# The recurrence of a hybrid attention, HGRN2 and expert block: operands made further ahead, heads started earlier, separate state sums, one scan

### What does this kernel compute?

```python
def hgrn2_chunkwise(q, f_logit, i, lower_bound):
    ...
    f = lb + (1.0 - lb) * jax.nn.sigmoid(f_logit.astype(jnp.float32))
    log_f = jnp.log(f)
    key = 1.0 - f
    qf = jax.nn.silu(q.astype(jnp.float32)) * (dk ** -0.5)
    ...
    def step(state, inp):
        qc, kc, vc, gc = inp
        cum = jnp.cumsum(gc, axis=-2)
        o_inter = jnp.einsum('bhtk,bhkv->bhtv', qc * jnp.exp(cum), state)
        diff = cum[:, :, :, None, :] - cum[:, :, None, :, :]
        decay = jnp.exp(jnp.where(causal[:, :, None], diff, -jnp.inf))
        attn = jnp.einsum('bhtk,bhsk,bhtsk->bhts', qc, kc, decay)
        o_intra = jnp.einsum('bhts,bhsv->bhtv', attn, vc)
        last = cum[:, :, -1:, :]
        state = (jnp.exp(last[:, :, 0, :])[..., None] * state
                 + jnp.einsum('bhsk,bhsv->bhkv', kc * jnp.exp(last - cum), vc))
        return state, o_inter + o_intra
    ...

def reference(...):
    ...
    for layer in range(DEPTH):          # DEPTH = 1
        h = h + token_mixer(rms_norm(h, ...), ...)   # w_in projection, dilated attention on half the width,
                                                     # hgrn2_chunkwise (4 heads of 128) on the other half, w_out
        h = h + expert_ffn(rms_norm(h, ...), ...)    # 32 experts, top 4
    return rms_norm(h, final_norm_w)
```

### What does the change do?

ACT and DVE make an operand two levels before the step that reads it, instead of one; the first operand of the next head is begun at step 8 instead of step 9, with its second operand in `second` at step 9. The running state sums are written into a buffer of their own in the still unused "va" region for the first three heads. The cumulated sum is one scan over all eight blocks, with a multiplier array `restart` that is 0 at the first token of each block and 1 elsewhere and that GpSimd fills once. GpSimd keeps the differences of levels 2 to 7, as before.

```diff
--- before.py
+++ after.py
@@ -194,7 +194,8 @@
         KT = RT[:, 5120:6144]
         QD = RT[:, 6144:7168]
         A = RT[:, 7168:8192]
-        SA = X[1]
+        SA = [words("va")[:, 0:1024]] * (GH_N - 1) + [X[1]]
+        restart = words("va")[:, 2048:3072]
         XH = [halves_of(words(kind)[:, at:at + 1024], "p (m s) -> p m s", m=2) for kind in ("ka", "qa") for at in (1024, 3072)]
 
         RB = RP[:, region["fh"]:region["ih"] + 4096]
@@ -708,6 +709,10 @@
             pool.wait_ge(consts_in, 16 * N_CONST)
             pool.tensor_copy(masks[:, :, :].rearrange("p l t -> p (l t)"), masks_f).then_inc(ones_set, 1)
             pool.tensor_tensor(ident16[:, :], ident[:, :], ident[:, :], ALU.mult).then_inc(ones_set, 1)
+            pool.wait_ge(lrow_sum, 3)
+            pool.memset(restart, 1.0).then_inc(ones_set, 1)
+            pool.wait_ge(ones_set, 5)
+            pool.memset(restart.rearrange("p (b t) -> p b t", b=TT)[:, :, 0:1], 0.0).then_inc(ones_set, 1)
 
             def difference(hd, m):
                 d = DE[m % 2]
@@ -926,22 +931,29 @@
                 decay(hd, 1)
                 split_hi(hd, 0)
 
+            def second(hd):
+                decay(hd, 2)
+                split_hi(hd, 1)
+
             def step(s):
                 hd, j = divmod(s, STEPS)
                 if s == 0:
                     head_start(0)
-                if j <= 5:
-                    decay(hd, j + 2)
-                    split_hi(hd, j + 1)
-                if j == 7:
+                    second(0)
+                if j <= 4:
+                    decay(hd, j + 3)
+                    split_hi(hd, j + 2)
+                if j == 6:
                     act.activation(dl[:, :], C.rearrange("p (b t) -> p b t", b=TT)[:, :, P - 1], ACT.Exp).then_inc(h_e, 1)
                     act.wait_ge(h_x, 9 * hd + 7)
                     act.activation(DE[0], C, ACT.Exp).then_inc(h_e, 1)
                 if j == 8:
                     act.wait_ge(h_step, PLACE[s] + 1)
                     act.activation(KT, pair(PLACE[s] % 2), ACT.Copy).then_inc(h_act_out, 1)
+                    if hd + 1 < GH_N:
+                        head_start(hd + 1)
                 if j == 9 and hd + 1 < GH_N:
-                    head_start(hd + 1)
+                    second(hd + 1)
                 if j == 10:
                     act.wait_ge(h_step, PLACE[s] + 1)
                     act.activation(A, pair(PLACE[s] % 2), ACT.Square).then_inc(h_sq, 1)
@@ -1230,8 +1242,6 @@
 
                 if m < 8:
                     dve.wait_ge(h_e, exp_at(hd, m))
-                    if hd and m == 1:
-                        dve.wait_ge(h_step, PLACE[STEPS * (hd - 1) + 10] + 1)
                     if hd or m >= 2:
                         dve.wait_ge(x_lo, LEVELS * hd + max(m - 1, 0))
                 if m < LEVELS:
@@ -1242,7 +1252,11 @@
                     link(dve.tensor_tensor(xl, el, kl, ALU.mult))
                     dve.tensor_tensor(xr, er, qr, ALU.mult).then_inc(h_x, 1)
                 elif m == 7:
-                    dve.tensor_tensor(X[1], DE[1], FH[:, hd, :], ALU.mult).then_inc(h_x, 1)
+                    if hd:
+                        dve.wait_ge(h_step, PLACE[STEPS * (hd - 1) + 10] + 1)
+                    else:
+                        dve.wait_ge(lrow_out, 16)
+                    dve.tensor_tensor(SA[hd], DE[1], FH[:, hd, :], ALU.mult).then_inc(h_x, 1)
                 else:
                     dve.wait_ge(h_e, EXPS * hd + EXPS)
                     dve.tensor_tensor(QD, DE[0], QH[:, hd, :], ALU.mult).then_inc(h_x, 1)
@@ -1256,25 +1270,27 @@
                 dve.tensor_copy(lbt[:, 0, :], lb[:, :]).then_inc(h_f, 1)
                 dve.wait_ge(h_g, hd + 1)
                 dve.tensor_scalar(FH[:, hd, :], FH[:, hd, :], -KSCALE, KSCALE, ALU.mult, ALU.add).then_inc(h_k, 1)
-                for b in range(TT):
-                    ins = dve.tensor_tensor_scan(Cb[:, b, :], ones[:, :], DE[0][:, b * P:(b + 1) * P], 0.0, ALU.mult, ALU.add)
-                ins.then_inc(h_d, 1)
+                dve.tensor_tensor_scan(C, restart, DE[0], 0.0, ALU.mult, ALU.add).then_inc(h_d, 1)
                 dve.wait_ge(h_d, 16 * hd + 1)
                 difference(hd, 0)
                 difference(hd, 1)
                 scaled(hd, 0)
 
+            def second(hd):
+                scaled(hd, 1)
+                split_lo(hd, 0)
+
             def step(s):
                 hd, j = divmod(s, STEPS)
                 if s == 0:
                     dve.wait_ge(proj_out, 8)
-                    dve.wait_ge(ones_set, 3)
+                    dve.wait_ge(ones_set, 6)
                     head_start(0)
-                if j <= 7:
-                    dve.wait_ge(h_x, 9 * hd + j + 1)
-                    scaled(hd, j + 1)
-                if j < LEVELS:
-                    split_lo(hd, j)
+                    second(0)
+                if j <= 6:
+                    scaled(hd, j + 2)
+                if j < LEVELS - 1:
+                    split_lo(hd, j + 1)
                 if j <= 7:
                     dve.wait_ge(h_step, PLACE[s] + 1)
                     to = A.rearrange("p (b t) -> p b t", b=TT)
@@ -1288,11 +1304,16 @@
                         src = pair(PLACE[s] % 2)[:, 0:512].rearrange("p (b n h) -> p b n h", b=TT, h=h)
                         ins = dve.copy_predicated(later_half(A, j), mask, src)
                     ins.then_inc(h_dve_out, 1)
+                if j == 8 and hd + 1 < GH_N:
+                    dve.wait_ge(h_x, 9 * hd + 9)
+                    if hd + 1 == 2:
+                        dve.wait_ge(proj_out, 24)
+                    head_start(hd + 1)
                 if j == 9:
 
                     dve.wait_ge(h_step, PLACE[s] + 1)
                     dve.wait_ge(h_e, EXPS * hd + EXPS - 1)
-                    sa = SA.rearrange("p (b v) -> p b v", b=TT)
+                    sa = SA[hd].rearrange("p (b v) -> p b v", b=TT)
                     su = pair(PLACE[s] % 2).rearrange("p (b v) -> p b v", b=TT)
                     link(dve.tensor_copy(sa[:, 1, :], su[:, 0, :]))
                     for b in range(1, TT - 1):
@@ -1301,10 +1322,7 @@
                             link(ins)
                     ins.then_inc(h_dve_out, 1)
                     if hd + 1 < GH_N:
-                        dve.wait_ge(h_x, 9 * hd + 9)
-                        if hd + 1 == 2:
-                            dve.wait_ge(proj_out, 24)
-                        head_start(hd + 1)
+                        second(hd + 1)
                 if j == 10:
 
                     dve.wait_ge(h_sq, 2 * hd + 1)
@@ -1758,7 +1776,7 @@
                 elif j == 8:
                     pe.wait_ge(h_x, 9 * hd + 8)
                     for b in range(TT):
-                        mm = pe.transpose(to[:, P * b:P * (b + 1)], X[1][:, P * b:P * (b + 1)], ident[:, :])
+                        mm = pe.transpose(to[:, P * b:P * (b + 1)], SA[hd][:, P * b:P * (b + 1)], ident[:, :])
                     ops = []
                 elif j == 9:
                     pe.wait_ge(h_act_out, 2 * hd + 1)
@@ -1768,7 +1786,7 @@
                     pe.wait_ge(h_dve_out, 10 * hd + 9)
                     pe.wait_ge(h_x, 9 * hd + 9)
                     ops = [(b, [(A[:, P * b:P * (b + 1)], IH[:, b, P * hd:P * (hd + 1)])]
-                            + ([(QD[:, P * b:P * (b + 1)], SA[:, P * b:P * (b + 1)])] if b else [])) for b in range(TT)]
+                            + ([(QD[:, P * b:P * (b + 1)], SA[hd][:, P * b:P * (b + 1)])] if b else [])) for b in range(TT)]
                 else:
                     pe.wait_ge(h_dve_out, 10 * hd + 10)
                     for b in range(TT):
@@ -1891,7 +1909,7 @@
             def turn_end():
                 t = TT - 1
                 halves16 = xn2h[t % 2].bitcast(F16).rearrange("p (m n) -> p m n", m=2)
-                pe.wait_ge(ones_set, 4)
+                pe.wait_ge(ones_set, 6)
                 pe.wait_ge(h_done, t)
                 for m, ready in enumerate((xn2_hi, xn2_lo)):
                     pe.wait_ge(ready, t + 1)
```

### What did one profiled run look like?

How to read it: one execution, slowest core, us unless ns; L and a number is a source line. 1 busy time by engine, 2 the same in 40 slices (tenths; PEclk the granted TensorE clock), 3 DMA queues, 4 the chain that set the end, 5 groups by cost and what they waited for, 6 DMA issues and landing times.

```text
span 1850.7 us, 51983 instructions
## 1 busy us (share of the span) xinstructions
PE 1721.2 (93%) x22558; PEld 1424.5 (77%) x22558; DVE 1479.7 (80%) x1690; ACT 1342.1 (73%) x1750; POOL 429.5 (23%) x367
## 2 busy tenths in 40 slices
PE   6998998999879869999999999999999999999995
PEld 3485775865554459899898898898898898898983
DVE  5277678565683598887989899899899899899986
ACT  5367675355672257777888888888988988988895
POOL 2042133000000068232221222222222222231221
PEclk9999999999999979999999999999999999999998
DMA  6112311321329589999999999999999999999995
GB/s 192 36 35 67 100 47 29 105 68 47 115 97 312 137 309 341 347 349 389 377 390 384 376 394 391 386 389 390 393 384 388 391 384 387 389 381 385 342 388 221
DMA packets 170659, 510.51 MB, mean 276 GB/s; under 512 B 35660, under 2 KB 50284, under 8 KB 170384
## 3 DMA queue, kind: packets, MB, share of 16 engines
q1 hardware_dynamic: 153376, 465.50, 67.6%
q0 software_dynamic: 15904, 37.50, 7.8%
q10 hardware_dynamic: 1152, 4.19, 0.6%
HBM read 466.69 MB, written 36.01 MB: 272 GB/s over the span
## 4 chain that ended last, share of the span: by engine, by line
DVE 36%; PE 33%; ACT 15%; issue 10%; POOL 2%; DMA 2%; SPq 1%; DVEq 0%; ACTq 0%; POOLq 0%
DVE RX L1495 14%; PE PS L1982 12%; DVE RP L1495 7%; PE PS L1721 7%; PE PS L1886 5%; ACT RX L1034 4%; PE PS L1728 4%; ACT RT L1071 2%; ACT RP L1034 1%; DVE RW L1587 1%; ACT RT L1076 1%; POOL table L774 1%; DVE RW L1598 1%; PE PS L2044 1%; DVE RW L1591 1%
## 5 line engine op out<-in xcount | busy, mean ns | idle before, releaser
L1982 PE MATMUL PS<-RT,RX 128*128 128x148 f16 (+20 forms) x10848 | 635.9, 221 | 5.3 <-DVE RT L1604 3.6
L1982 PEld LDWEIGHTS PS<-RT,RX 128*128 128x128 f16 x10848 | 626.9, 98 | 10.3 <-issue 6.5
L1495 DVE SCALAR_TENSOR_TENSOR RX<-RP,RX 128x2048 f16<-128x2048 f32 x256 | 572.7, 2282 | 6.6 <-ACT RX L1034 6.6
L1034 ACT ACTIVATE RX<-RP 128x2048 f16<-128x2048 f32 x256 | 473.9, 1913 | 51.0 <-PE PS L1982 50.9
L1495 DVE SCALAR_TENSOR_TENSOR RP<-RP 128x2048 f16<-128x2048 f32 x128 | 289.7, 2283 | 44.8 <-ACT RP L1034 44.7
L1982 PE MATMUL PS<-RT,RP 128*128 128x148 f16 (+20 forms) x4704 | 282.2, 222 | 3.7 <-DVE RP L1495 3.6
L1982 PEld LDWEIGHTS PS<-RT,RP 128*128 128x128 f16 x4704 | 275.9, 98 | 5.1 <-issue 5.1
L1034 ACT ACTIVATE RP<-RP 128x2048 f16<-128x2048 f32 x128 | 241.5, 1910 | 43.1 <-PE PS L1982 41.8
L1721 PE MATMUL PS<-RX,RW 128*128 128x512 f16 x768 | 179.4, 391 | 3.0 <-DVE RW L1181 3.0
L1721 PEld LDWEIGHTS PS<-RX,RW 128*128 128x128 f16 x768 | 75.4, 101 | 91.7 <-issue 10.5
L1728 PE MATMUL PS<-RW,RX 128*128 128x256 f16 x1152 | 132.1, 275 | 0.0
(11 more groups left out here) (308 smaller groups left out, 2186.4 us busy)
## 6 DMA issues: line engine op xcount, KB each, us to landing
RP<-in_w_gate_up SPq DMA_DIRECT2D x128, 2048.0 KB, 15.0
RP<-in_w_down SPq DMA_DIRECT2D x32, 2048.0 KB
RP<-in_w_down SPq DMA_DIRECT2D x32, 1536.0 KB
RP<-in_w_down SPq DMA_DIRECT2D x32, 512.0 KB
RT<-in_w_in SPq DMA_DIRECT2D x27, 256.0 KB, 2.8
RQ<-in_w_in SPq DMA_DIRECT2D x27, 256.0 KB, 2.9
shifted_dram<-lrow_dram SPq DMA_DIRECT2D x8, 576.0 KB, 5.3
RP<-in_x SPq DMA_DIRECT2D x8, 512.0 KB, 8.5
```

What stands on the lines that cost most here:

```text
L1034: act.activation(to[:, 0, 2 * h:2 * h + 2, :], src[:, 2 * h:2 * h + 2, :], ACT.Copy, scale=WS).then_inc(hi_done, 1)
L1495: dve.scalar_tensor_tensor(to[:, 1, 2 * h:2 * h + 2, :], src[:, 2 * h:2 * h + 2, :], WS, to[:, 0, 2 * h:2 * h + 2, :], ALU.mult, ALU.subtr ...
L1982: mm = pe.matmul(to, w[:, a, k, P * f:P * (f + 1)], moving[:, b, kk, :], start=(first and m == 0), stop=(final and m == 2))
```

### How long did it take before?

| what | value |
|---|---|
| median of 3 executions | 1857.91 us |
| lowest and highest | 1852.64 and 1859.88 us |
| the profiled execution, its own time | 1852.37 us |
| its span in the trace | 1850.7 us |
| mean granted TensorE clock | 0.981 |
| TensorE busy | 1721.2 us (93%) |
| DVE busy | 1479.7 us (80%) |
| ACT busy | 1342.1 us (73%) |
| GpSimd busy | 429.5 us (23%) |

### What was expected?

The prediction took TensorE to set the pace in the recurrence. It summed 15 us of waits removed - 4.5 us of new waits + 3 us of clock = 13.5 us, from 1857.9 to about 1844 us, 8 in 10 between 1835 and 1856.

### What happened to the run time?

The edit saved 0.59% of the run time.

The changed kernel took 1842.81 us (median of five, 1838.05 to 1852.18) against 1855.77 us before (five, 1852.64 to 1859.88). The ratio is 0.9941, 95% interval 0.9916 to 0.9966. Timed again in the series of experiments it took 1842.27 us against 1855.24 us, ratio 0.9939 (0.9911 to 0.9966). So it is faster by 0.6%, about 13 us.

What follows compares the result with a forecast made beforehand.

Steps and rivals of the forecast that it cites:

- The total, 1844 us: Whole kernel: 1857.9 us less 13.5 us, about 1844 us, 8 times in 10 between 1835 and 1856.
- the mechanism in the recurrence: Recurrence, roughly 80 to 350 us: TensorE sets the pace and waits 11 times, 20.9 us, for the fp16 remainder.
- about 15 of 19 us: Recurrence: about 19 us of remainder waits left to remove; about 15 counted on, as ACT is nearly full near 160.
- the later stages would follow on unchanged: After the recurrence: later stages unchanged, so the 13.5 us gain arrives at the end.
- The split between the two parts: Recurrence: operands two levels ahead finish remainders one slot early; head start moves where DVE is busy 1.69 us of 10.
- the new wait before the output matmuls of step 10: State sums behind the next head's start on DVE: about 1.5 us for each of three heads, 4.5 us.
- The clock term: TensorE in the recurrence: fewer stops should return about 3 us of clock.
- One scan in place of eight: Head start on DVE: one scan for eight (2.62 us) saves about 0.4 us a head, off the path.
- The first head's first wait: Start of the first head: the wait of about 1.6 us stays, because nothing precedes it.
- The way to the other side: Recurrence: delayed sums stop TensorE 6 us or more each head, clock falls, ending near 1862 us; no separate chance given.

### Why was the prediction right, and where it was not?

The main cause of the 13 us is that DVE and ACT begin the next head while DVE would have waited for TensorE (it was busy 1.69 us in the 10 us from 130; after the change 6.92), and that operands made two levels ahead then find room. With the start moved back to step 9, behind the state sums, and the levels still two ahead, the kernel took 1855.42 us, as before the change. Neither part alone brings the whole: with only the levels two ahead the kernel took 1855.7 us, as before; with only the heads early 1850.72 us; with both 1842.27 us, beside 1855.24 us before the change. With both, the waits of TensorE fell from 21.3 us to 13.4 and 11.8 in two traces, and the recurrence became 10.6 and 13.8 us shorter. With both undone and the one scan and the own buffer kept it took 1855.75 us.

**The total, 1844 us, was right** (measured 1842.8 us, and 1842.3 us again). So was the mechanism in the recurrence: TensorE sets the pace there, and its 20.9 us of waits for the remainder would mostly go. They fell to 2.8 us, and another 1.9 us appeared for the masked copy of a level out of PSUM. I had counted on about 15 of 19 us; it was 16 in the first trace (20.9 less 4.7) and 18 in the second (20.9 less 3.1). That the total came so close is in part luck: this gain was put too small and so was the cost of the state sums, below, and the two errors offset each other. That the later stages would follow on unchanged is not shown: in the two traces of the change the expert stage was 7.1 and 5.6 us longer than in the one of before.

**The split between the two parts was not made, and my theory after the result had it wrong.** The prediction said that making operands two levels ahead finishes each remainder about one slot before its matmul, and gave the early start of heads as an additional relief. I then held that the two levels bring the gain and the early start costs. The kernel with only the two levels ahead refutes that: its waits within the heads went, but DVE's extra work at step 0 held back the diagonal of step 0, for whose PSUM pair the transpose of step 11 waited 4.07, 4.32 and 4.32 us, and the total of the waits was 21.6 us against 21.3. An operand made further ahead is paid for in the same queue; it gains only where the queue had been idle.

**The term mis-sized was the new wait before the output matmuls of step 10.** I had put the state sums, now behind the next head's start on DVE, at about 148 us and the cost at 1.5 us a head, 4.5 in all. In the first head the sums ended at 147.5 and the wait was 0.62 us. In the next two it was 3.96 and 4.07 us, 8.7 in all, since there two more remainders stand between start and sums as well (in the second head both of weights, in the third one of weights and one of a projection), and the first of them waits 1.64 us for ACT, whose queue is filled by the same head start. I had read one head's slots and multiplied. With the sums put ahead of the differences these waits were gone and the recurrence was 5.9 to 9.1 us shorter, so their place on DVE is the cause.

The Trainium skill bears on this: PSUM — Partial Sum Buffer, in "Engine vs sequencer instructions", says that the queues of ScalarE, VectorE and GpSimd are strictly first in, first out. The trace agrees: the sums stood from 141.78, when step 9 had ended, to 144.89 us behind work that nothing yet needed.

**The clock term, about 3 us, fits in size.** The recurrence became 10.6 us shorter in the first trace and 13.8 in the second, the waits 7.9 and 9.5 us; the rest, 2.7 and 4.3 us, I put down to matmuls that no longer run at a lower granted clock, less what the new waits cost. Before, four projection groups were stretched by 4.8 us in sum (6.85 us against 5.34 for one after a wait of 3.60); in the first trace of the change one was (6.99 us against 5.40), in the second none. Against that, step 10 took 4.6 and 3.2 us more in two heads together than at 3.51 us each, its time where nothing waited. The rest is the balance of these and of smaller matmuls behind the waits, as a level of 1.44 us behind the wait of 3.60 (0.86 otherwise); no run measured the clock's part alone.

**One scan in place of eight** saved 0.34 us a head on DVE (2.28 against 2.62), forecast at 0.4 and off the path; the kernel with nothing else changed but this and the buffer took the time of before. By the code the buffer is a condition of the second operand at step 9: the array that this operand fills had held the sums, and it had to wait for step 10. No run tried the early order without it. **The first head's first wait** stayed, as forecast: 1.61 us before, 2.81 and 1.18 us in two traces after.

**The way to the other side**, waits of 6 us or more in each head, did not come: none was longer than 4.07 us.

What stays open: the expert stage lasted either 1081.3 to 1082.0 us (three traces, none of a kernel that gained) or 1086.4 to 1088.4 us (five, four of them of kernels that gained). The forms go with one early wait of ACT for a load, 4.6 to 4.9 us against 9.1 to 9.7. What delays that load was not tried, and the difference hides the gain in a comparison of single profiles.

### What carries over to other kernels?

When several engines go through one list in order, making operands further ahead is worth something only where the engine that makes them would otherwise stand idle; find that stretch in the windows view first, and put the longest chain (here decay bound, logarithm, key scaling and scan) there. Then ask for each moved block what now stands behind it: a short operation that the busy engine needs soon, like the state sums here, goes ahead of it. Count such a wait in every repetition of the pattern, because what else shares the queue differs from one to the next.

### What did the runs show of the hardware that I had not expected?

A wait of some 4 us cost more than its length. Before step 10 of the heads in the changed kernel TensorE waited 0.62, 3.96 and 4.07 us, and the same 30 recorded fp32 matmuls then took 3.59, 5.21 and 6.45 us (4.98 us for the last in the second trace); the granted clock was 0.83 in the window from 210, between the levels of 2.4 and 1.2 GHz on average. Short waits had no such price: in the kernel before, the matmuls of a level took 0.88 us after a wait of 1.00 and 0.86 after one of 1.83, but 1.44 us after 3.60.

GpSimd's differences and DVE's operations slow each other down, and which of the two loses depends on which starts first. In the kernel before, one remainder started while a GpSimd operation was running and took 2.12 us, not 1.22:

```profile
96.42 1.55 POOL L720 TENSOR_TENSOR RT<-RT 128x512 f32<-128x512 f32 x1
96.93 2.12 DVE L1252 TENSOR_TENSOR RP<-RT,RP 128x1024 f16<-128x1024 f32 x1
98.00 1.06 ACT L911 ACTIVATE RT<-RT 128x1024 f32<-128x1024 f32 x1 [2.08 <-POOL RT L720]
98.04 1.91 POOL L719 TENSOR_TENSOR RT<-RT 128x512 f32<-128x512 f32 x1
```

Nineteen others started about 0.2 us ahead of a GpSimd operation and took 1.22 us all the same. In fifteen of these cases it was an operation of L719, which took 1.89 or 1.90 us, against 1.04 at its shortest:

```profile
102.86 1.22 DVE L1252 TENSOR_TENSOR RP<-RT,RP 128x1024 f16<-128x1024 f32 x1
...
103.08 1.89 POOL L719 TENSOR_TENSOR RT<-RT 128x512 f32<-128x512 f32 x1 [2.02 <-DVE RT L1243]
```

The Trainium skill, SBUF — State Buffer, in "SBUF: two separate sides", says that a DVE operation with two SBUF inputs and a GpSimd operation that reads SBUF take turns on a port pair, and that the one that starts first has it for its whole instruction. The trace agrees: in both cases the later one is the longer one.
